# A hybrid mixer and hierarchical MoE block on one core: two more weight pieces held, expert inputs gathered from the unnormalised residual, and a blocked output projection

### Which function is being tuned?

```python
def hybrid_layer(x, ...):
    h = rms_norm(x, attn_norm)
    proj = h @ w_in                                    # conv, MLA, stick-breaking, three gates
    ...
    merged = gates[0] * y_a + gates[1] * y_b + gates[2] * y_c
    x = x + merged @ w_o
    h2 = rms_norm(x, ffn_norm)
    x = x + hierarchical_moe(h2, ...)
    return x

def hierarchical_moe(h, w_rg, b_rg, w_re, b_re, w_g, w_u, w_d):
    g_prob = softmax(h @ w_rg + b_rg)                  # 4 groups, the best one taken
    g_w, g_idx = top_k(g_prob, 1)
    e_sel = (h @ w_re + b_re) of the chosen group      # 8 experts in a group
    e_w, e_idx = top_k(softmax(e_sel), 2)              # two experts for each token
    combine = one_hot(g_idx * 8 + e_idx) * g_w * e_w / sum(e_w)
    for e in range(32):
        act = silu(h @ w_g[e]) * (h @ w_u[e])          # 1024 -> 256
        out = out + combine[:, e] * (act @ w_d[e])     # 256 -> 1024
    return out

def reference(x, ...):
    for l in range(2):
        x = hybrid_layer(x, ...)
    return rms_norm(x, final_norm)
```

### What does the change do?

- Two more spare places are cut from the area that holds values and scores, free once `pT` has been read, so 22 expert pieces can be held. Room for them comes from shared buffers: the gathered input `xe` lies on the output staging row `yS`, one `PW` lies in the rope buffer, one router weight tile serves both layers, and the normalised copy `xn` is gone.
- The gather reads the residual `xs` itself with a column stride of 8; a small matmul (`rs`) gathers the row scale of each slot, and ScalarE applies it when it copies the gate and up products out. The transpose of `PW` moves behind the gate products.
- `wo` runs as eight blocks of 256 columns with its weights cut by columns; each block's transposes and router products run inside the next blocks, and the squares are summed by blocks. The choice of experts counts, for each candidate, how many others beat it.
- In the last quad of each layer the down weights load as two halves of 512 columns for all four experts, and down products, scatter and adds go by halves; the final norm is split between DVE and ScalarE.
- The `z`, `pvs` and `pvm` matmuls are issued in another order, and the counts of filler matmuls change.

```diff
...
-AWAKE_FIRST, AWAKE_ROUTE, AWAKE_LAST = 8, 18, 16
+WO_BLOCKS = 4
+WB = D // WO_BLOCKS
+AWAKE_FIRST, AWAKE_LAYER, AWAKE_TILE, AWAKE_ROUTE, AWAKE_LAST = 8, 3, 2, 13, 16
...
-AREA = 17984
+AREA = 18208
+PAD = 224
 RING = 14
-SPARES = 6
+SPARES = 8
...
+        for n in range(2 * WO_BLOCKS):
+            if n:
+                p.place(("tr2", l, n - 1), "dve", 3 + (n - 1) % 2)
+            p.place(("wo", l, n), "dve", n % 3)
+        p.place(("route", l, 0), "dve", 5)
+        p.place(("tr2", l, 2 * WO_BLOCKS - 1), "dve", 3 + (2 * WO_BLOCKS - 1) % 2)
+        p.place(("route", l, 1), "dve", 6)
+        p.place(("rank", l), "dve", 7)
...
+    return (("s", l, 5), ("kT", l, 3), ("pvm", l, 1), ("wo", l, 0), ("wo", l, 2 * WO_BLOCKS - 1), ("route", l, 1), ("pT", l, 5), ("pT", l, 5))[k]
...
+        wr = [sb("wr", [P, DC, NG + E])] * DEPTH
...
+        spare += [area[:, a0:a0 + PIECE] for a0 in (2 * CB * T, 2 * CB * T + PIECE)]
+        assert 2 * CB * T + 2 * PIECE <= l0_at
+
         yS = cut(1, D, back=l1_at)[:, 0, :]
-        assert at[0] <= lat_at
-        gus = cut(1, 512, back=lat_at)[:, 0, :]
+        xe = yS.rearrange("p (c s) -> p c s", c=DC)
...
+                elif name == "wo":
+                    dst, src = block_unit(name, l, i), w_o[l, :, WB * i:WB * (i + 1)].rearrange("(c p) n -> p c n", p=P)
...
+                elif in_halves(name, i):
+                    if i < E - 1:
+                        continue
+                    for hh in range(2):
+                        cols = slice(hh * 512, (hh + 1) * 512)
+                        for e in range(E - QE, E):
+                            sp.dma_start(down_unit(name, l, e)[:, :, cols],
+                                         A["w_exp_down"][l, e].rearrange("(p c) n -> p c n", c=FC)[:, :, cols]).then_inc(half_landed[hh], 16)
+                    continue
...
+            def turn_block(l, n):
+
+                k, t = n // TT, n % TT
+                wait_read(pe, "wo", l, n)
+                ps = begin("tr2", l, n)
+                for i in range(2):
+                    c = 2 * k + i
+                    mm = pe.transpose(ps[:, i * P:(i + 1) * P], xs[:, t, c * P:(c + 1) * P], ident[:])
+                mm.then_inc(pe_done, 1)
+
+            def route_block(l, n):
+
+                k, t = n // TT, n % TT
+                ps = begin("route", l, t) if k == 0 else B("route", l, t)
+                wait_read(pe, "tr2", l, n)
+                for c in range(2 * k, 2 * k + 2):
+                    mm = pe.matmul(ps[:, 0:NG + E], hT[:, c, t * P:(t + 1) * P], wr[l][:, c, :],
                                    start=c == 0, stop=c == DC - 1)
-                return mm
+                if k == WO_BLOCKS - 1:
+                    mm.then_inc(pe_done, 1)
...
+            def down(l, pr, hh):
+
+                ps = begin("down", l, pr, hh)
+                for c in range(FC):
+                    for e in range(QE):
+                        mm = pe.matmul(ps[e * SLOTS:(e + 1) * SLOTS, :],
+                                       aT[:, c, 1, e * SLOTS:(e + 1) * SLOTS],
+                                       down_unit("ed", l, QE * pr + e)[:, c, hh * 512:(hh + 1) * 512],
+                                       start=c == 0, stop=c == FC - 1, skip_group_check=True)
+                mm.then_inc(pe_done, 1)
+
+            def scatter(l, pr, t, hh):
+
+                j = 2 * t + hh
+                if pr == 0:
+                    begin("moe", l, j)
+                wait_read(pe, "sT", l, pr)
+                wait_read(pe, "down", l, pr, hh)
+                mm = pe.matmul(B("moe", l, j)[:, :], sS[:, t * P:(t + 1) * P],
+                               yS[:, hh * 512:(hh + 1) * 512],
+                               start=pr == 0, stop=pr == QUADS - 1, skip_group_check=True)
+                if pr == QUADS - 1:
+                    mm.then_inc(pe_done, 1)
...
+                for js in ((0, 2), (1, 3), (4, 5)):
+                    for j in js:
+                        begin("z", l, j)
+                    per = 2 if js[0] < 4 else 4
+                    q0 = 0 if js[0] < 4 else P
                     nq = T - q0
                     for i in range(per):
-                        h = head_at(h0 + i)
-                        r0 = SBD * (h % 2)
-                        mm = pe.matmul(ps[:, i * nq:(i + 1) * nq], ksT[r0:r0 + SBD, h // 2, k0:k0 + P],
-                                       qsT[r0:r0 + SBD, h // 2, q0:T], start=True, stop=True)
-                    mm.then_inc(pe_done, 1)
+                        for j in js:
+                            h = head_at((2 * j if j < 4 else 4 * (j - 4)) + i)
+                            r0 = SBD * (h % 2)
+                            mm = pe.matmul(B("z", l, j)[:, i * nq:(i + 1) * nq], ksT[r0:r0 + SBD, h // 2, q0:q0 + P],
+                                           qsT[r0:r0 + SBD, h // 2, q0:T], start=True, stop=True)
+                            if i == per - 1:
+                                mm.then_inc(pe_done, 1)
...
-                for k in range(4):
-                    wait_unit(pe, "wo", l, k)
-                for j in range(4):
-                    ps = begin("wo", l, j)
-                    t, hh = j // 2, j % 2
+                for n in range(2 * WO_BLOCKS):
+                    k, t = n // TT, n % TT
+                    if t == 0:
+                        wait_unit(pe, "wo", l, k)
+                    ps = begin("wo", l, n)
                     for c in range(DC):
-                        if j == 0 and c == DC - 2:
+                        if n == 0 and c == DC - 2:
                             wait_merged(pe, l, 1, 3)
-                        if j == 3 and c == HC:
-                            logits = begin("route", l)
-                            route_tile(logits, l, 0)
-                        w = rows_unit("wo", l, c // 2)
-                        mm = pe.matmul(ps[:, :], merged[:, c, t * P:(t + 1) * P], w[:, c % 2, hh * 512:(hh + 1) * 512],
+                        if n and c == HC:
+                            turn_block(l, n - 1)
+                        mm = pe.matmul(ps[:, 0:WB], merged[:, c, t * P:(t + 1) * P], block_unit("wo", l, k)[:, c, :],
                                        start=c == 0, stop=c == DC - 1)
                     mm.then_inc(pe_done, 1)
-                    if j == 2:
-                        wait_read(pe, "wo", l, 1)
-                        turn_x("tr2", l, 0)
-                wait_read(pe, "wo", l, 3)
-                turn_x("tr2", l, 1)
-                route_tile(logits, l, 1).then_inc(pe_done, 1)
+                    if n == 0:
+                        pe.wait_ge(wr_ready, l + 1)
+                    else:
+                        route_block(l, n - 1)
                 ps = begin("rank", l)
+                keep_awake(ps, AWAKE_TILE)
+                turn_block(l, 2 * WO_BLOCKS - 1)
+                keep_awake(ps, AWAKE_TILE)
+                route_block(l, 2 * WO_BLOCKS - 1)
                 keep_awake(ps, AWAKE_ROUTE)
...
-                                mm = pe.matmul(ps[:, cc * P:(cc + 1) * P], xn[:, t, c * P:(c + 1) * P],
+                                mm = pe.matmul(ps[:, cc * P:(cc + 1) * P], xs[:, t, c:D:DC],
                                                Pq[pr % 2][:, t, :, :], start=t == 0, stop=t == TT - 1)
                         mm.then_inc(pe_done, 1)
 
+                    ps = begin("rs", l, pr)
+                    for t in range(TT):
+                        mm = pe.matmul(ps[:, 0:1], Pq[pr % 2][:, t, :, :], nst[:, 3, 6 + t:7 + t], start=t == 0, stop=t == TT - 1)
+                    mm.then_inc(pe_done, 1)
+                    wait_read(pe, "gather", l, pr, 0)
+
+
+                    for e in range(QE):
+                        wait_unit(pe, "eg", l, QE * pr + e)
+                    expert_products("eg", l, pr, range(DC)).then_inc(pe_done, 1)
                     pe.wait_ge(pw_ready, 2 * (QUADS * l + pr) + 2)
                     ps = begin("sT", l, pr)
                     for t in range(TT):
-                        mm = pe.transpose(ps[:, t * P:(t + 1) * P], PW[pr % 2][:, t, :, :], ident[:])
+                        mm = pe.transpose(ps[:, t * P:(t + 1) * P], PW[:, t, :, :], ident[:])
                     mm.then_inc(pe_done, 1)
-                    wait_read(pe, "gather", l, pr, 0)
-
-
-                    for e in range(QE):
-                        wait_unit(pe, "eg", l, QE * pr + e)
-                    expert_products("eg", l, pr, range(DC)).then_inc(pe_done, 1)
...
+                    if pr < QUADS - 1:
+                        for e in range(QE):
+                            wait_unit(pe, "ed", l, QE * pr + e)
+                        for hh in range(2):
+                            down(l, pr, hh)
+                        for j in range(4):
+                            scatter(l, pr, j // 2, j % 2)
+                    else:
+                        for hh in range(2):
+                            pe.wait_ge(half_landed[hh], 16 * QE * (l + 1))
```

(117 more changed lines are left out.)

256 lines of the change are left out of this document (108 added, 148 removed).

### What did one profiled run look like?

How to read it: one execution, slowest core, us unless ns; L and a number is a source line. 1 busy time by engine, 2 the same in 40 slices (tenths; PEclk the granted TensorE clock), 3 DMA queues, 4 the chain that set the end, 5 groups by cost and what they waited for, 6 DMA issues and landing times.

```text
span 1044.0 us, 14357 instructions
## 1 busy us (share of the span) xinstructions
PE 953.1 (91%) x6196; PEld 672.3 (64%) x6196; DVE 365.4 (35%) x671; ACT 181.4 (17%) x428; POOL 14.4 (1%) x44
## 2 busy tenths in 40 slices
PE   8999999999988988897899999999999988877765
PEld 5788787888564544553548887888884744444433
DVE  2123633873244130321130416548643342211103
ACT  3140103110031110111120401121101311110102
POOL 0000000000000000000000000000000000000000
PEclk9999999999998997998999999999999989998989
DMA  9974226442559999999999142444533699999993
GB/s 269 352 267 161 81 88 235 161 180 105 199 238 373 422 424 423 424 422 424 410 269 390 57 160 81 158 165 161 202 139 143 245 422 422 422 424 422 424 422 162
DMA packets 78496, 285.78 MB, mean 274 GB/s; under 512 B 20320, under 2 KB 22368, under 8 KB 53472
## 3 DMA queue, kind: packets, MB, share of 16 engines
q1 hardware_dynamic: 78432, 284.84, 69.5%
HBM read 283.77 MB, written 1.05 MB: 273 GB/s over the span
## 4 chain that ended last, share of the span: by engine, by line
PE 75%; DMA 16%; DVE 4%; issue 2%; ACT 1%; SPq 1%; DVEq 0%; ACTq 0%
PE bank L662 29%; PE bank L722 8%; DMA area<-in_w_exp_down 8%; PE bank L949 5%; DMA ring<-in_w_exp_down 5%; PE bank L734 5%; PE bank L676 5%; PE bank L1012 4%; PE bank L1024 4%; PE bank L982 3%; DMA hT<-in_w_exp_up 3%; DVE area L1642 2%; PE bank L901 1%; PE bank L868 1%; PE bank L694 1%
## 5 line engine op out<-in xcount | busy, mean ns | idle before, releaser
L662 PE MATMUL bank<-hT,ring 128*128 128x256 f32 x1408 | 308.9, 379 | 0.0
L662 PEld LDWEIGHTS bank<-hT,ring 128*128 128x128 f32 x1408 | 266.9, 190 | 37.9 <-issue 1.9
L734 PE MATMUL bank<-ring,area 128*32 128x256 f32 x1408 | 122.5, 389 | 9.1 <-DMA hT<-in_w_exp_up 4.6
L734 PE MATMUL bank<-area 128*32 128x256 f32 x544 | 100.1, 393 | 7.6 <-DMA ring<-in_w_exp_up 5.4
L734 PEld LDWEIGHTS bank<-ring,area 128*32 128x32 f32 x1408 | 61.1, 112 | 42.6 <-issue 14.1
L722 PE MATMUL bank<-area,ring 128*128 128x256 f32 x384 | 86.5, 379 | 0.0
L1012 PE MATMUL bank<-ring,area 128*32 128x512 f32 x368 | 65.2, 662 | 19.1 <-DMA area<-in_w_exp_down 8.8
L1024 PE MATMUL bank<-area 128*128 128x512 f32 x128 | 64.3, 649 | 19.9 <-issue 19.9
L1299 DVE RECIPROCAL area<-area 128x512 f32<-128x512 f32 x24 | 80.5, 3353 | 0.8
L722 PEld LDWEIGHTS bank<-area,ring 128*128 128x128 f32 x384 | 73.0, 190 | 9.9
L982 PEld LDWEIGHTS bank<-area 128*128 128x128 f32 x512 | 61.1, 196 | 9.0 <-issue 9.0
(11 more groups left out here) (263 smaller groups left out, 827.3 us busy)
## 6 DMA issues: line engine op xcount, KB each, us to landing
ring<-in_w_in SPq DMA_DIRECT2D x48, 1024.0 KB, 9.9
ring<-in_w_exp_down SPq DMA_DIRECT2D x47, 1024.0 KB, 19.0
ring<-in_w_exp_gate SPq DMA_DIRECT2D x45, 1024.0 KB, 21.8
ring<-in_w_exp_up SPq DMA_DIRECT2D x45, 1024.0 KB, 20.5
area<-in_w_exp_gate SPq DMA_DIRECT2D x18, 1024.0 KB, 18.2
area<-in_w_exp_up SPq DMA_DIRECT2D x16, 1024.0 KB, 25.0
area<-in_w_exp_down SPq DMA_DIRECT2D x16, 1024.0 KB, 24.5
ring<-in_w_o SPq DMA_DIRECT2D x8, 1024.0 KB, 6.8
```

The costliest lines, as they stand in the source:

```text
L662: mm = pe.matmul(ps[:, b * T:(b + 1) * T], w[c // HC][:, c % HC, c0:c0 + P], hT[:, c, :], start=c == 0, stop=c == DC - 1)
L734: mm = pe.matmul(ps[mine, 0:FE], xe[:, c, mine], in_unit(name, l, QE * pr + e)[:, c, :], start=c == 0, stop=c == DC - 1, skip_group_check= ...
```

### What were the times without the change?

| | before |
|---|---|
| time, median of 3 | 1047.59 us |
| the profiled execution's own time | 1045.74 us |
| its span | 1044.0 us |
| PE busy | 953.1 us (91%) |
| DVE, ACT, POOL busy | 365.4, 181.4, 14.4 us |
| DMA | 285.78 MB, 274 GB/s over the span |
| chain that ended last | PE 75%, DMA 16%, DVE 4%, issue 2% |
| experts' part of layer 0 and of layer 1 | about 307 to 524 us, 826 to 1036 us |

### Faster or slower?

The kernel now needs 1.8% more time.

The changed kernel takes 1068.2 us (median of 4), against 1048.0 us for the kernel before, measured beside it: a ratio of 1.018 (1.016 to 1.021). It is 20 us slower, where 20 us less was forecast. The span of its profiled execution is 1062.6 us, against 1044.0.

What follows compares the result with a forecast made beforehand. TensorE bounds attention, projection and router; HBM bounds the experts' part. 5.0 + 3.6 - 0.8 + 1.7 + 1.2 = 10.7 us each layer, 21.4 for both: 1026 us; with 1 to 2 us lost, 1027 us, range 1019 to 1036.

Steps and rivals of the forecast that it cites:

- the small scale matmul: Experts' part: the scale matmul replaces the PW transpose ahead of the gate products; claimed 0, elsewhere hidden.
- The slower TensorE parts of the middle quads cost nothing: Experts' part: last landing is first release plus pieces not yet held, so slower PE parts there cost nothing.
- Two more pieces held: Experts' part, at the first slot release: 2 x 1.049 MB at 423 GB/s, 5.0 us less for each layer.
- Halves of the last quad: Behind the last landing: only half of the 8.2 us of down, wait and scatter left, about -3.6 us each layer.
- The term for the narrower lines of the half loads: Half loads of down weights: 391 GB/s against 423 on 4.2 MB, +0.8 us for each layer.
- The router's choice: From first logits to member matrix: 4.7 us falls to 3.0 with fewer linked steps, -1.7 us for each layer.
- The blocked projection: Projection: shortens what follows its last block, adds small matmuls and one bank wait inside; about 0.
- The z products: 3.8 us of the chain; alternating row halves may overlap them, -1.2 us for each layer.
- The clock: Blocked projection and following attention: small waits lower the clock, some 20 us each layer, about 1066 us; slower 0.04.

### Why was the prediction wrong?

**The main cause: the gather reads the residual with a step of 8 float32 between the columns of its weights.** This makes the changed kernel 20 us slower where 20 us less was forecast. Each of the gather's weight loads takes 335 ns instead of 196, the gather of a quad 7.52 us instead of 3.57. With that step alone put into the kernel before, it took 1072.1 us against 1048.7, 2.3% more; with the permuted copy put back into the changed kernel (21 pieces held), it took 1045.4 us against the changed kernel's 1068.2. The prediction priced the small scale matmul that the change adds beside the gather (rightly at nearly nothing: 0.34 us in a quad, in place of a transpose) and never the new access pattern of the gather itself. That is the step that failed. The trace of before had the rows for a warning: the gather's 32 instructions in a quad followed each other every 112 ns (3.57 us), while one of its weight loads lasted 196 ns on average. A load longer than the spacing is a sign that the loads set the pace there; in the changed kernel the load grew by 139 ns and the spacing by 123, to 235.

The Trainium skill, page "SBUF - State Buffer", section "Door 1: The DMA port swizzle", says that SBUF has lines of 16 bytes and that at least two accesses to a line are needed for full speed. The runs agree: with 16 and with 32 bytes between elements every access is on a new line, and the loads took 328 and 334 ns. The same passage concludes that 4 float32 elements can be stepped for free; here a step of 4 cost 132 ns on each load and 2% of the time, and the measurement decides. That the lines are the reason is not shown: a step of 2, which meets each line twice, was not run.

**"The slower TensorE parts of the middle quads cost nothing" held for the slack there was, and no further.** A quad that waits for no weights took 21.3 us before and takes 25.05 now; eight of them are about 170 and 200 us (the first is longer, and the last counts only up to its down products). In layer 1 the stretch from the first gather to the last down products took 202.0 us before, so some 31 us of it were slack behind the transfers, and that swallowed all of the growth: 200.8 us now. Layer 0 runs a further block of 32 tokens in mid-stream, 23.2 us on TensorE before and 25.7 now, as its gather reads with the same step. Its stretch took 208.1 us, so its slack was only about 14 us; it now takes 225.9 us, which is the 200 and the 25.7 us with no slack left. These 17.9 us are nearly the whole loss. The prediction saw one stretch of the last quads of layer 1 (TensorE busy 21.4 of 31 us) and took it for both layers.

**Two more pieces held, forecast 10 us.** The mechanism is right where transfers set the end: with the contiguous gather, 20 instead of 21 pieces cost 6.4 us (room for a 22nd beside the copy was not made). In the changed kernel TensorE sets the end, its chain holds 1% of transfers, and taking both pieces away cost only about 3.5 us.

**Without the step the forecast would still have missed.** Apart from the pieces, it had a gain of 5.7 us for each layer, 11.4 in all. With the permuted copy back and the same 20 pieces as before, these parts together lost 3 us (1051.8 us, against 1048.7). The next paragraphs say where.

**Halves of the last quad, forecast 5.6 us net gain for both layers.** This failed even with the gather repaired. The prediction took the landing of the down weights for the event that starts the down products. In the kernel before the TensorE path from the last up weights was nearly as long: the up products on them began at 1018.14, the fillers ended at 1026.96 (1023.22 + 3.74), and the down products began at 1027.93, after an idle time of 0.97 us.

```profile
1018.14 1.93 PE L734 MATMUL bank<-ring,area 128*32 128x256 f32 x32 [2.69 <-DMA ring<-in_w_exp_up]
...
1023.22 3.74 PE L648 MATMUL bank<-ident 128*128 128x128 f32 x32
```

So halves could bring at most that forward. What they did was to put two waits of TensorE into the path, each for the copy of one half of the down products, on ScalarE and on VectorE (0.8 and 1.1 us at the end of the kernel with the permuted copy back and 21 pieces; in the kernel before there was one, of 0.85 us). From the last down products to the end, with the split final norm, the changed kernel took 17.6 us instead of 16.1, and to the next layer's projection 13.8 instead of 11.6. With the permuted copy back and 21 pieces the kernel took 1045.4 us; undoing the halves there, together with an earlier copy on VectorE, gave 1043.3 us, some 2.5 us less by the ratios, with intervals that overlap; between the traces of the two, the parts behind the last down products are 2.1 and 1.1 us shorter. The term for the narrower lines of the half loads, 0.8 us, was about right in its rate: 385 GB/s beside the last up products where 391 was assumed.

The kernel of 1045.4 us, with the permuted copy and 21 pieces, shows a further cost that the forecast of the gains had put at nothing: TensorE waited longer for the last up weights of each layer, and the up products behind that wait ran mostly at the lower clock, 6.3 us in place of 3.9. That alone takes back the 2 us by which the held piece had brought them forward.

**The router's choice, forecast to fall from 4.7 us to 3.0 in each layer, was sized right.** It takes 3.0 us (303.97 to 306.97), counted from the logits of the second tile of tokens; those of the first are now made inside the blocks, at 301.70, where the 4.7 us held both, so the saving is a little under the 1.7 us of the forecast:

```profile
303.97 0.25 DVE L1372 SCALAR_TENSOR_TENSOR area<-bank,nst,rbias 128x36 f32<-128x36 f32 x1 [0.23 <-PE bank L740]
...
306.74 0.23 DVE L1665 TENSOR_TENSOR member<-area 128x64 bf16<-128x64 f32 x1
```

**The blocked projection, forecast about 0, cost a wait.** In layer 0 its first block uses the bank that the last `y` products hold until VectorE has read them, behind a reciprocal of 3.35 us; before, the projection began at once:

```profile
269.17 5.42 PE L1028 MATMUL bank<-ring,area 128*128 128x256 f32 x24 [2.66 <-DVE area L1408]
```

The prediction foresaw a bank wait but put no length to it. Its 2.7 us eat more than the 1.5 us by which the projection and the router together became shorter in layer 0 (39.1 us from the first block to the first gather, against 40.6). In layer 1 the wait is 0.7 us. The first gather of layer 0 is 0.8 us later, of which 0.7 stand already at the first products of the kernel, whose weights land later.

**The z products** went from 3.83 to 2.89 us on TensorE, 0.9 where 1.2 was forecast. From the first projection of layer 1 to its first gather the changed kernel is 2.6 us faster, all these parts together.

**The clock, named as the strongest way to a slower time, was not it**: over the whole kernel it rose from 0.967 to 0.991, while TensorE waits less. The 1066 us named for that way, from 20 us for each layer for which no row was given, is close to the outcome by accident.

### What carries over to other kernels?

An operand's access pattern is part of an instruction's price: when a change drops a copy and reads the source with a step, look up the rows of the loads that will read it, and ask whether they are hidden; here a 4 us copy on an engine that was otherwise idle was saved in each layer, and the 16 gathers together took 63 us more of TensorE. Before a slower instruction is called free because its engine waits elsewhere, add up the slack for each layer or phase, as one of them may have far less. And before splitting the last transfer, follow the chain from the transfer before it: if the work behind that one ends within a microsecond of the last landing, halves can gain no more than that, and their serial steps come on top.

### What did the runs show of the hardware?

- Float32 weight loads of 128 x 128 with 16 or 32 bytes between columns took 328 and 334 ns where contiguous ones took 196, in two different buffers. Transposes that read the residual showed less of it: their loads took 188 ns at a step of 8 and 141 without a step, in the same kernel.
- In the kernel with the permuted copy back and 21 pieces, TensorE was idle for 4.59 us (layer 0) and 4.42 us (layer 1) before the last up weights, and the granted clock over the next 7 us was 0.58 (between its levels of 1.2 and 2.4 GHz, mostly the lower); the products of the first half took 3.64 us. In the kernel before, the idle time there was 1.80 and 2.69 us, the clock 1.00 in both layers, and each half took 1.93 us. The same kernel with the copy back and 20 pieces shows both: 2.10 us idle and 1.93 us in layer 0, 4.49 us idle and a clock of 0.58 in layer 1. So the stage that waited longer for its data was also slower once they were there.
